# A two-layer attention and expert block on one core: token selection by an indirect DMA for experts 1 to 7, with a new spread of the modulation loads

**Trace summary.** The page is one execution under the profiler, slowest core; times in us unless marked ns, Lnnn a source line. Parts: engine busy times, 40 slices in busy tenths (PEclk is TensorE's granted clock), DMA queues, the critical chain, the costliest instruction groups (busy, mean ns, idle before and its releaser), DMA issues.

```text
span 1959.1 us, 31009 instructions
## 1 busy us (share of the span) xinstructions
PE 1881.2 (96%) x10140; PEld 1592.3 (81%) x10140; DVE 1542.3 (79%) x1995; ACT 1236.0 (63%) x1600; POOL 28.7 (1%) x40
## 2 busy tenths in 40 slices
PE   5999998999999999999999999999999999999996
PEld 3789886789998898877788888888888888888885
DVE  6586687655555866675898998989989899898997
ACT  2544443466545545434687787877878778787784
POOL 2000000000000000000100000000000000000000
PEclk9999998999999999999999999999999999999998
DMA  9696687556664756576499998999999999899992
GB/s 294 179 285 178 194 275 262 172 172 186 188 193 131 214 154 202 186 252 240 155 390 355 352 379 316 388 364 338 379 319 384 375 328 382 317 387 372 330 379 101
DMA packets 325509, 541.11 MB, mean 276 GB/s; under 512 B 20499, under 2 KB 137673, under 8 KB 325433
## 3 DMA queue, kind: packets, MB, share of 16 engines
q1 hardware_dynamic: 318354, 534.85, 79.3%
q10 hardware_dynamic: 6056, 2.66, 0.5%
q0 software_dynamic: 1024, 2.61, 0.5%
HBM read 538.96 MB, written 1.09 MB: 276 GB/s over the span
## 4 chain that ended last, share of the span: by engine, by line
PE 87%; DVE 7%; issue 2%; ACT 2%; DMA 1%; SPq 0%; DVEq 0%; ACTq 0%
PE ps L1203 26%; PE ps L1205 25%; PE ps L1204 25%; PE ps L1445 2%; DVE mod L1823 2%; PE ps L1400 1%; DVE w_lo L1813 1%; PE ps L1606 1%; PE ps L1583 1%; DMA raw<-in_w_in 1%; DMA raw<-in_w_mod 1%; PE ps L1420 1%; ACT w_hi L954 1%; DVE lifted L1951 1%; DVE merged L1954 1%
## 5 line engine op out<-in xcount | busy, mean ns | idle before, releaser
L2068 DVE TENSOR_TENSOR e_lo<-e_raw,e_hi 128x1024 fp32r<-128x1024 f32 x672 | 786.4, 1221 | 26.6 <-ACT e_hi L1095 9.9
L1095 ACT ACTIVATE e_hi<-e_raw 128x1024 fp32r<-128x1024 f32 x672 | 704.2, 1062 | 153.2 <-PE ps L1205 153.2
L1203 PE MATMUL ps<-e_hi,xg_hi 128*128 128x512 f32 x896 | 354.3, 395 | 1.4 <-DVE e_lo L2068 0.8
L1205 PE MATMUL ps<-e_hi,xg_lo 128*128 128x512 f32 x896 | 349.3, 390 | 0.0
L1204 PE MATMUL ps<-e_lo,xg_hi 128*128 128x512 f32 x896 | 348.9, 389 | 0.0
L1813 DVE TENSOR_TENSOR w_lo<-raw,w_hi 128x1024 fp32r<-128x1024 f32 x184 | 219.6, 1199 | 105.9 <-ACT w_hi L954 102.4
L1203 PE MATMUL ps<-ht_hi,w_hi 128*128 128x256 f32 x864 | 249.6, 289 | 8.9 <-ACT vals L983 5.1
L1204 PE MATMUL ps<-ht_lo,w_hi 128*128 128x256 f32 x864 | 245.6, 284 | 0.0
L1205 PE MATMUL ps<-ht_hi,w_lo 128*128 128x256 f32 x864 | 245.6, 284 | 0.0
L954 ACT ACTIVATE w_hi<-raw 128x1024 fp32r<-128x1024 f32 x184 | 189.1, 1035 | 87.0 <-PE ps L1205 48.1
L1205 PEld LDWEIGHTS ps<-e_hi,xg_lo 128*128 128x128 f32 x896 | 168.2, 188 | 36.0
(11 more groups left out here) (246 smaller groups left out, 2311.5 us busy)
## 6 DMA issues: line engine op xcount, KB each, us to landing
e_raw<-in_w_exp_gate SPq DMA_DIRECT2D x224, 512.0 KB, 5.4
e_raw<-in_w_exp_up SPq DMA_DIRECT2D x224, 512.0 KB, 6.0
e_raw<-in_w_exp_down SPq DMA_DIRECT2D x224, 512.0 KB, 5.3
raw<-in_w_in SPq DMA_DIRECT2D x136, 512.0 KB, 5.1
raw<-in_w_mod SPq DMA_DIRECT2D x96, 512.0 KB, 5.2
raw<-in_w_ff_gate SPq DMA_DIRECT2D x22, 512.0 KB, 4.6
raw<-in_w_ff_up SPq DMA_DIRECT2D x22, 512.0 KB, 4.0
raw<-in_w_ff_down SPq DMA_DIRECT2D x22, 512.0 KB, 4.4
```

The costliest lines, as they stand in the source:

```text
L1095: A(e_hi[:, hl, :], e_raw[:, slot, :], copy).then_inc(e_high, 1)
L1203: mm(dst, lhs[0], rhs[0], start=start, stop=False)
L1205: return mm(dst, lhs[1], rhs[0], start=False, stop=stop)
L2068: TT(e_lo[:, k % HE, :], e_raw[:, k % RE, :], e_hi[:, k % HE, :].bitcast(F32), ALU.subtract)\
```

**Old kernel.**

- median of three runs: 1962.36 us (1959.42 to 1962.71)
- the profiled execution's own time: 1960.92 us
- its span in the profile: 1959.1 us
- TensorE matmul busy: 1881.2 us (96%)
- VectorE busy: 1542.3 us (79%)
- ScalarE busy: 1236.0 us (63%)
- GpSimd busy: 28.7 us (1%)
- moved by DMA: 541.11 MB, mean 276 GB/s
- mean granted TensorE clock: 0.991 of full speed

**Task.**

```python
for l in range(2):
    mod = silu(c) @ w_mod[l] + b_mod[l]                 # six rows of 1024: sh1, sc1, g1, sh2, sc2, g2
    h = rms_norm(x, norm_mix_g[l]) * (1 + sc1) + sh1
    x = x + g1 * hybrid_mixer(h, ...)                   # diff, dilated and forgetting attention, gates, w_out
    h = rms_norm(x, norm_ffn_g[l]) * (1 + sc2) + sh2
    if l == 0: f = (silu(h @ wg) * (h @ wu)) @ wd       # 1024 -> 2816 -> 1024
    else:                                               # 8 experts, 1024 -> 3584 -> 1024, top 2 per token
        gate = softmax over the two largest of h @ w_router, zero elsewhere
        f = sum(gate[:, e] * swiglu(h, wg[e], wu[e], wd[e]) for e in range(8))
    x = x + g2 * f
return rms_norm(x, final_norm_g)
```

**Patch.** Seven things are changed. (1) For experts 1 to 7 GpSimd keeps the 256 token rows and a list of token numbers in DRAM. The list has one place for each pair of rank and expert; it is blanked, filled by four indirect DMAs and read back as `slots`. One indirect DMA per expert fetches up to 128 rows into `x_tok`, TensorE turns them by eight fp32 transposes, and ScalarE and VectorE split them from PSUM. Expert 0 is still picked by matmul. (2) `pick_t` comes from a comparison on VectorE instead of `turn_pick`. (3) The mod units in the mixers go by a table of quotas per attention task, from task 0 to task 19, instead of a weighted share from task 3 on. (4) The small parameters are prepared a little earlier, beside the first `v` units, and the late bias loads start three tasks earlier. (5) A Silu activation on one column stands between mixer 0 and the norm behind it. (6) The first round of the dense loop is unrolled on ScalarE. (7) A Newton step of the reciprocal root takes two dependent steps of two one-column operations instead of three steps of one two-column operation.

```diff
+QUOTAS = ((1, 1, 1, 1, 2, 2, 3, 3, 3, 3, 3, 3, 3, 3, 3, 2, 3, 2, 3, 3),
+          (1, 1, 1, 1, 1, 1, 2, 2, 2, 2, 2, 2, 2, 2, 2, 2, 2, 1, 1, 2))
-    begin = next(i for i, o in enumerate(ops) if o[0] == "scores" and o[2]["t"] == 3)
-    spare = [(i > begin) * {"qk": 0, "v": 3, "gate": 3, "lift": 3, "scores": 2, "values": 2}.get(o[0], 0) ...]
+    for t, n in enumerate(units):
+        spots = places[t][:10]      # the first ten of the qk, v, gate, lift and values operations of task t
+        for k in range(n):
+            i = spots[k * len(spots) // n]
+            after[i] = after.get(i, 0) + 1
...
@@ gpsimd
-                pool.wait_ge(scores_done, 4 + gr)
+                pool.wait_ge(scores_done, 1 + gr)
...
+            pool.dma_start(tokens[0:S, :].rearrange("(i p) d -> p i d", p=P), htok[:]).then_inc(tokens_stored, 16)
+            for k in range(2):
+                for i in range(NT):
+                    pool.indirect_dma_start(listed, bass.IndirectOffsetOnAxis(ap=place_u[:, k, i:i + 1], axis=0),
+                                            tok_id[:, i:i + 1], None).then_inc(list_written, 16)
+            pool.dma_start(slots[:], listed[0:P * NE, :]...).then_inc(slots_landed, 16)
+            for e in range(1, NE):
+                pool.wait_ge(e_gather, 2 * e)
+                pool.indirect_dma_start(x_tok[:], None, tokens, bass.IndirectOffsetOnAxis(ap=slots[:, e:e + 1], axis=0))\
+                    .then_inc(fetched, 16)
@@ scalar
+            A(stat[:, 60:61], ident[:, 0:1], ACT.Silu)      # between mixer(0) and norm_high(1)
-                with act.Fori(0, DENSE_LOOPS) as it:
+                dense_block(0, 2)
+                dense_block(1, 5)
+                with act.Fori(1, DENSE_LOOPS) as it:
+                def gathered_halves(k):
+                    for half in range(2):
+                        act.wait_ge(e_gather, 2 * k + half + 1)
+                        A(xg_hi[:, 4 * half:4 * half + 4, :], ps[:, 5 + half, :]..., copy).then_inc(x0_high, 1)
@@ tensor
+                def fetch_turn(e):
+                    pe.wait_ge(fetched, e * 16)
+                    for half in range(2):
+                        for j in range(4):
+                            kb = 4 * half + j
+                            last = pe.transpose(ps[:, 5 + half, j * P:(j + 1) * P], x_tok[:, kb * P:(kb + 1) * P], ident[:])
+                        last.then_inc(e_gather, 1)
-                    turn_pick()
+                    if n:
+                        turn_pick()
-                        gather((e + e0) + 2)
+                        if n == 0:
+                            fetch_turn(e + 1)
+                        else:
+                            gather((e + e0) + 2)
@@ vector
-                    step(TT(t, y, y, ALU.mult))
-                    step(TT(t, t, h, ALU.mult))
-                    step(STT(y, t, 1.5, y, ALU.subtract, ALU.mult))
+                    both([TS(t[:, i:i + 1], y[:, i:i + 1], y[:, i:i + 1], h[:, i:i + 1], ALU.mult, ALU.mult) for i in range(NT)])
+                    both([TS(y[:, i:i + 1], t[:, i:i + 1], 1.5, y[:, i:i + 1], ALU.subtract, ALU.mult) for i in range(NT)])
+            def places():     # between the first unit splits of expert 0 and routing_weights
+                ids = iota_s[:, 0, 0:NE].unsqueeze(1).broadcast_to([P, NT, NE])
+                step(STT(route[:, 4], table[:, 0, :, 1:NE + 1], float(NE), ids, ALU.mult, ALU.add))
+                step(TT(route[:, 6:8], route[:, 1:3], route[:, 4].unsqueeze(1).broadcast_to([P, 2, NT, NE]), ALU.mult))
+                step(V.tensor_reduce(place_f[:], route[:, 6:8], AX_X, ALU.add))
+                V.tensor_copy(place_u[:], place_f[:]).then_inc(places_ready, 1)
+                def gathered_halves_low(k):
+                    for half in range(2):
+                        dve.wait_ge(x0_high, 2 * k + half + 1)
+                        TT(xg_lo[:, 4 * half:4 * half + 4, :], ps[:, 5 + half, :]..., xg_hi[...], ALU.subtract)
+                def select(e):
+                    TS(pick_t[:].rearrange("p i t -> p (i t)"), iota_s[:].rearrange("p i t -> p (i t)"),
+                       slots_f[:, bass.ds(e, 1)], None, ALU.is_equal)
```

More of the change, by code:

```diff
@@ L187, in mixer_ops @@
         woven.append(("gain", None, dict(src="norm_ffn_g", l=l)))
-    last = max(i for i, o in enumerate(ops) if o[0] == "turn_merged") - 8
-    begin = next(i for i, o in enumerate(ops) if o[0] == "scores" and o[2]["t"] == 3)
-    spare = [(i > begin) * {"qk": 0, "v": 3, "gate": 3, "lift": 3, "scores": 2, "values": 2}.get(o[0], 0) for i, o in enumerate(ops[:last])]
+    units = QUOTAS[l]
+    t = -1
+    places = {}
+    for i, o in enumerate(ops):
+        t = o[2]["t"] if o[0] == "scores" else t
+        if t >= 0 and o[0] in ("qk", "v", "gate", "lift", "values"):
+            places.setdefault(t, []).append(i)
+    after = {}
+    for t, n in enumerate(units):
[3 more added lines that the diff above has]
+            after[i] = after.get(i, 0) + 1
+    last = places[19][9]
     for i, o in enumerate(ops):
         woven.append(o)
[L194 to L197, removed]
+        if o[0] == "scores":
+            while done < len(todo) and todo[done][0] == "mod_sum":
+                woven.append(todo[done])
+                done += 1
+        for _ in range(after.get(i, 0)):
+            while todo[done][0] == "mod_sum":
+                woven.append(todo[done])
+                done += 1
+            woven.append(todo[done])
+            done += 1
+        if i == last:
+            woven += todo[done:]
+            done = len(todo)
     assert done == len(todo)
@@ L493, in trunk @@
         iota_s = eplace("iota_s", [P, 2, P])
+        tok_id = eplace("tok_id", [P, NT], I32)
+        blank = eplace("blank", [P, 2 * NE], I32)
+        place_f = eplace("place_f", [P, 2, NT])
+        place_u = eplace("place_u", [P, 2, NT], U32)
+        slots = eplace("slots", [P, NE], U32)
+        slots_f = eplace("slots_f", [P, NE])
+        x_tok = place("x_tok", [P, D], where=arena2)
         route = eplace("route", [P, 8, NT, NE])
@@ L504, in trunk @@
         ps = ctx.enter_context(nc.psum_tensor("ps", [P, 8, 512], F32))
+        tokens = nc.dram_tensor("tokens", [S + 1, D], F32, kind="Internal").ap()
+        listed = nc.dram_tensor("listed", [S * NE, 1], I32, kind="Internal").ap()
         scratch = nc.dram_tensor("bias_rows", [N_BIAS + 1, NJ], F32, kind="Internal").ap()
@@ L547, in trunk @@
         x0_high = sem("x0_high")
+        ids_made = sem("ids_made")
+        tokens_stored = sem("tokens_stored")
+        list_blank = sem("list_blank")
+        places_ready = sem("places_ready")
+        list_written = sem("list_written")
+        slots_landed = sem("slots_landed")
+        fetched = sem("fetched")
+        half_high = sem("half_high")
+        half_low = sem("half_low")
         xt_scaled = sem("xt_scaled")
@@ L859, in _ @@
                 g.tensor_tensor(htok[:, i, c_], x[:, i, c_], A2[:, c_], ALU.mult).then_inc(x_scaled, 1)
+            g.iota(tok_id[:], pattern=[[P, NT]], base=0, channel_multiplier=1).then_inc(ids_made, 1)
+            g.iota(blank[:], pattern=[[0, 2 * NE]], base=S, channel_multiplier=0).then_inc(ids_made, 1)
+            g.memset(x_tok[:], 0.0).then_inc(ids_made, 1)
+            pool.wait_ge(ids_made, 3)
+            pool.dma_start(listed.rearrange("(p c) o -> p (c o)", p=P), blank[:]).then_inc(list_blank, 16)
+            pool.dma_start(tokens[S:S + 1, :], x_tok[0:1, :]).then_inc(tokens_stored, 16)
+            pool.wait_ge(h_ready, 2 * NT)
+            pool.dma_start(tokens[0:S, :].rearrange("(i p) d -> p i d", p=P), htok[:]).then_inc(tokens_stored, 16)
+            pool.wait_ge(places_ready, 1)
+            pool.wait_ge(list_blank, 16)
+            for k in range(2):
+                for i in range(NT):
+                    pool.indirect_dma_start(listed, bass.IndirectOffsetOnAxis(ap=place_u[:, k, i:i + 1], axis=0),
+                                            tok_id[:, i:i + 1], None).then_inc(list_written, 16)
+            pool.wait_ge(list_written, 16 * 2 * NT)
+            pool.dma_start(slots[:], listed[0:P * NE, :].bitcast(U32).rearrange("(p e) o -> p (e o)", p=P))\
+                .then_inc(slots_landed, 16)
             pool.wait_ge(hl_done, NT)
+            pool.wait_ge(tokens_stored, 32)
+            pool.wait_ge(e_gather, 2)
             g.memset(moe[:], 0.0).then_inc(e_consts, 1)
+            pool.wait_ge(slots_landed, 16)
+            for e in range(1, NE):
+                pool.wait_ge(e_gather, 2 * e)
+                pool.indirect_dma_start(x_tok[:], None, tokens, bass.IndirectOffsetOnAxis(ap=slots[:, e:e + 1], axis=0))\
+                    .then_inc(fetched, 16)
         @block.scalar
@@ L984, in mixer @@
                                 .then_inc(bank_read[i], 1)
+                        if l == 0 and a["dst"] == 0:
+                            small_parameters()
                     elif kind == "gate" and a["last"]:
@@ L1003, in mixer @@
```

(59 more changed lines are left out.)

**Predicted.** The prediction took TensorE to set the pace in the expert stage; its terms, 20 + 2 - 1.5 + 4 + 1.3 + 1.5, about 27 us off 1962.4, gave 1935 us, between 1924 and 1947 us.

**Effect.** The edit saved 0.54% of the run time.

The changed kernel takes 1951.80 us (median of 5 runs, 1949.21 to 1954.38) against 1962.36 us: 10.6 us less, a ratio of 0.9946 with a 95% interval of 0.9933 to 0.9959. The profiled execution has a span of 1949.9 us. 27 us less were forecast, so the way was right and the time lies outside the stated range.

The account below looks back on a forecast made before the run.

Parts of the forecast that it names:

- the 20.5 us forecast for it: Expert stage: the terms 20 + 2 - 1.5 us, for seven hand-overs, the dropped `turn_pick` matmuls and the give-back.
- TensorE sets the pace of the experts, so time taken from its stream comes off the end: Expert stage: TensorE busy 122.00 of 122.00 us; time cut there shortens the kernel if VectorE and DMA can follow.
- the way by which the forecast could have failed: Expert stage: DMA share 0.97 is the true limit, experts stay at 122 us, kernel near 1970 us; slower given 0.03.
- A hand-over saves 2.85 us: Between experts: eight transposes of 0.7 to 0.8 us replace 3.61 us of gather matmuls, seven times, 20 us.
- the two transposes of the pick matrix: Expert stage: the two `turn_pick` matmuls go, 0.23 us times eight, nearly 2 us saved.
- The 1 to 2 us that I gave back for VectorE's smaller room: Expert stage: VectorE's room shrinks from 10.4 to about 8 us and the token split passes ScalarE first; costs 1 to 2 us.
- The mod units save 4 us by starting earlier: Mixers: mod units started at task 0 move partly to where TensorE hides them; 4 us saved, uncertain both ways.
- Shorter Newton chains save 1.5 us: Ahead of the experts: shorter Newton chains take about 1.5 us off the chain.
- The early Silu saves 1.28 us: Ahead of the experts: the early Silu takes the 1.28 us table load out of the chain.
- The place arithmetic adds about 1 us, offset by the picks that go: Before the routing weights: new place arithmetic adds about 1 us, offset by the picks that go.

**Why the prediction was half right.**

**The main cause.** The gain is the shorter hand-over between experts: 2.19 us for each of seven, 15.3 us. The hand-over gave less than the 20.5 us forecast for it, since the next product waits for the low part of the hidden product, 2.0 us behind the start of its transposes. And it came out at 10.6 us in all, not 27, because the change also made two things dearer. The rewritten Newton step of the reciprocal root takes 0.86 us instead of 0.59; with it put back alone the kernel took 1943.5 us instead of 1951.8. And four row sums of the w_mod products were put in a row in the mixer of layer 1; with the sums spread alone it took 1945.1 us. The two were not tried together; if they added, the kernel would take about 1937 us, which is an estimate from these two runs.

**TensorE sets the pace of the experts, so time taken from its stream comes off the end: right about the DMA queues, wrong at the hand-over.** The forecast took this to hold as long as VectorE and the DMA queues can follow. The DMA share went from 0.97 to 1.00 and the rate to 367 GB/s, and TensorE had no wait for a DMA in the experts. So the way by which the forecast could have failed, experts held at 122 us by the DMA queues, did not come about: an expert takes 121.1 us. What broke the rule is the wait for the hidden product's low part, told next. The fetched rows are there in time:

```profile
L1711 PEld LDWEIGHTS ps<-ident,x_tok x56: 139/141/143, 1077.8 to 1805.3; 128*128 128x128 f32 x56
L1711 PE MATMUL ps<-ident,x_tok x56: 272/272/273, 1077.9 to 1805.4; 128*128 128x128 f32 x56
L931 POOL DMA_INDIRECT x_tok<-tokens,slots x7: 936/943/2564, 988.5 to 1684.8; - x7
```

```profile
x_tok<-tokens,slots POOLq DMA_INDIRECT x7, 5.3
```

They land in 5.3 us (median), and are needed 89 us (the first) to 120 us after the fetch is issued.

**A hand-over saves 2.85 us: missed, it is 1.95, and 2.19 with the two transposes of the pick matrix.** The step counted TensorE's operations and took the rest of the stream to follow at once. But the down product behind them needs the hidden product's low part, 2.0 us behind the start of its transposes (TensorE, ScalarE 0.60, VectorE 0.69 us), and the 3.61 us of gather had covered that. The trace before showed it where no gather stands, at the end of the last expert, with a wait of 1.41 us. With the eight transposes done twice an expert took 121.14 us instead of 121.08: TensorE's time is free there. The 1 to 2 us that I gave back for VectorE's smaller room were for another wait and too small. The step's 20.5 us in all came to 15.3.

**The mod units save 4 us by starting earlier: missed in the layer 1 mixer, where the row of sums cost 9 us.** The step looked at where the units go and not at the sums that follow each part of 16 units. The new loop puts all of a part's sums behind the next scores. In mixer 1 these are four, through one PSUM bank, each waiting for ScalarE's copy; TensorE idled for 2.56 us, the granted clock went to its lower level, 1.2 GHz, for 10.2 us, and the stretch between two tasks took 31.0 instead of 18.7 us. All four profiled executions with these sums in a row there had it, with 29.7 to 31.0 us and 6.8 to 10.2 us at the lower clock. The Trainium skill (TensorE: Matmul & The Clock Gate, What's actually happening) says that the gate follows how busy the array has been recently; the row before the fall, 2.56 us of idle, agrees. The same four sums in a row in the kernel before, at another task and at full clock, cost 4.8 us of time (1.4 to 7.3 by the interval). Without the row of sums the quotas seem to give what was forecast: 1945.1 us with quotas and spread sums, 1950.8 with the mod units placed as before. In the two profiles 6.1 of the 7.2 us between them lie in the mixer of layer 0 and the way from it to the dense part. How much of it is the lower clock, 23.9 against 37.5 us of it up to the experts, stays open.

**Shorter Newton chains save 1.5 us: wrong in sign.** The step counted dependent operations, six instead of nine, and took each for as long as before. A `tensor_scalar` that reads both its scalars from one-column operands takes 270 ns and one that reads one 210 ns (medians), against 160 ns for a two-column `tensor_tensor`, and there is one for each of two columns. Nor are there five calls but thirteen, eight of them in the early tasks of the mixers, where the chain of waits of the changed kernel runs through them. With the old step put back alone the kernel was 8.3 us faster, where the forecast had the new step 1.5 us faster.

**The early Silu saves 1.28 us: right.** Before, ScalarE loads its table from 401.91 us for 1.28 us ahead of the first unit of the dense part; after, 0.14 us lie between the last rounding of the norm's output and that unit where 1.58 lay. The Trainium skill (ScalarE: Activation LUTs, What ACT_TABLE_LOAD costs) gives about 1283 ns for a load; the trace agrees. It adds a drain of some 1380 ns, and no such gap is in this trace. No run takes the early Silu apart from the unrolled first round of the dense loop. The two together took out more than was forecast: the kernel before has 20 table loads from 401.91 us to the end of the dense part, two in each round, and the changed kernel has none. The second load, ahead of the first Silu, had put that Silu off by another 0.7 us. The later ones cost nothing that shows: from the first Silu of the dense part to the first scores of mixer 1 it takes 212.6 us against 211.4.

**The place arithmetic adds about 1 us, offset by the picks that go: right.** It takes 0.8 us, from 966.9 to 967.7 us. The way from the last Newton call ahead of the experts to their first Silu came out 0.81 us longer (21.26 against 20.45 us), and with the old Newton step put back it took 20.44 us.

What stays open: how much of the 8.3 us of the Newton step is the step itself and how much the lower clock that goes with it; and why the last stage, from the last Silu of the experts on, is 1.8 us shorter in the changed kernel. Ahead of the last Newton call VectorE is idle for 0.86 us there and for 3.44 us in the kernel before, with nothing shown that it waited for. With the old Newton step put back that wait was 3.14 us and the stage 1.5 us longer again, so in that one place the new step comes with a gain.

**What to carry to other kernels.**

Work taken out of a full engine saves time only down to the longest chain that it used to cover: look at what the next instruction on that engine waits for, and how long that takes. When a loop is re-woven, follow the small operations that ride along, as well as the large ones; a run of small ones through one PSUM bank costs a round trip each, and may take the clock with it. A chain that is covered in most places may lie open in one: read its length there before you take the cover away. Before a chain is rewritten into fewer dependent steps, take each new operation's duration from a row of the same form, and count its callers in the trace.

**What the runs showed of the hardware.**

- Fetching up to 128 rows of 4 KB by one indirect DMA took 5.3 us (median of seven, 4.9 to 9.1) from issue to landing.
- A `tensor_scalar` on VectorE over 128x1 takes 262 to 275 ns with two one-column scalar operands and 203 to 216 ns with one; `tensor_tensor` over 128x2 takes 160 to 164.
- TensorE went to the lower clock, 1.2 GHz, behind 2.56 us of idle time with four short sums around it, and within a wait of 3.00 us when the mod units were placed as before and the new Newton step stayed; it did not behind a wait of 2.23 us at that same place in the kernel before, nor behind three waits of 0.8 to 1.1 us when the four sums stood in a row in the kernel before. In the mixers a lower clock of 3.4 to 10.2 us at a time came and went with small changes of the order.
- DMA went on from 356 to 367 GB/s in the expert stage without TensorE waiting for it, at a share of 1.00: the share alone doesn't tell that the queues are the limit.
